# Late stages with four output rows whole and four by token halves, and a following projection with six chunks by halves

## The chip, the cores and the metric

The kernel runs on one core of one Trainium2 chip. The metric is the device time of the program in microseconds (us), lower is better. The two kernels differ only in the order in which work is issued, in a few waits, in which PSUM banks are used and in one small operation that goes to another engine. The engines are TensorE (PE), VectorE (DVE), ScalarE (ACT), GpSimd (POOL) and SyncE (SP), which issues most transfers.

## The reference

Two transformer-like networks follow each other, on 512 tokens of width 1024 (the first one also has 256 context tokens). The second network, where nearly all of the change lies, is for each of two layers `l`:

```
x = x + 0.5 * rms_norm(swiglu_2(rms_norm(x, pre0), gate1, up1, down1), post0)     # "a{l}"
h = rms_norm(x, pre1) ; p = h @ w_in[l]                                           # "in{l}"
l == 0: mix = concat(block attention(p), gated linear recurrence(p)) @ w_out[0]   # "out0"
l == 1: mix = (b * causal_conv3(c * xt)) @ w_out[1]   with b, c, xt = thirds of p # "out1"
x = x + rms_norm(mix, post1)
x = x + 0.5 * rms_norm(swiglu_2(rms_norm(x, pre2), gate2, up2, down2), post2)     # "b{l}"
swiglu_2(h, wg, wu, wd) = (silu(h @ wg) * (h @ wu)) @ wd      # inner width 2816
rms_norm(x, g) = x * rsqrt(mean(x * x over the width) + 1e-6) * g
```

The first network ends with x + g_f * swiglu(...) and a final norm. Every `rms_norm` needs the sum of squares over the whole width before anything can be scaled by it.

## The kernel before

**Layout.** Activations lie with the width on the 128 partitions, in 8 chunks (`NC`) of 128, and the 512 tokens (`SEQ`) along the free axis. Each product is made of three matmuls in fp32r (`te_product`, L459): high part of the weights times high part of the activations, high times low, low times high. Weights come as panels of 8 x 128 rows by 256 columns (1 MB), that is two output chunks. A panel lands in one of two `raw` buffers (`sp_panels`, L376: the transfer of panel n waits until the low part of panel n-2 has been made). `ac_split` (L395) copies it to its high part WH on ScalarE, `ve_split` (L402) subtracts for the low part WL on VectorE; TensorE waits for WL. WH and WL have four slots, freed when the last product with that panel is done (`B.mark(("panel", ...))`).

**Order.** Each engine runs one list of instructions in the order in which the code emits it. There is no planner: who is late is decided by these lists and by the semaphore waits in them (B and T count TensorE's results, V those of VectorE, A those of ScalarE, H and L the high and low panels). `SPLITS` (L101) says at which step of which stage a panel is split.

**Stages.** A feed-forward block has an up projection and a down projection in three groups of 8, 8 and 6 inner chunks. The last down projection of a block, and the out projection, are "late" stages (`te_late`, L510; `LATE`: ff1.down2, a0.down2, out0, b0.down2, a1.down2, out1, b1.down2). The one that follows each of the first six is a "wide" stage (`te_wide`, L465: a0.up0, in0, b0.up0, a1.up0, in1, b1.up0). Between them lies a boundary with two norms: the norm of the result (`before`), added to x, and the norm of the new x (`stage`). The second one's root is not needed for the products, since it is a factor per token: it is multiplied in when the wide stage's results leave PSUM (RN, L2453, L2538).

**The boundary before the change.** `te_late` makes all 8 output chunks for the first 256 tokens (half 0), then all 8 for the other 256 (half 1). In half 1, ahead of chunk 2, four one-column matmuls (`te_part`, L531) add up the squares of half 0 over the partitions. ScalarE takes the root (`ac_half_root`, L2215), VectorE inverts it (`ve_half_inverse`), and ahead of chunk 3 `te_spread` (L539) spreads it over the partitions. `te_wide` makes chunks 0 to 3 for half 0, input chunk by input chunk, then for half 1; chunks 4 and up are made for all 512 tokens. The parts and spreads of the other root halves lie between these products. `ve_boundary` (L2277) and `ac_boundary` (L2238) are the matching lists of VectorE and ScalarE: for each output chunk the result (L2386), its square on ScalarE (L2228) and the sum of squares on VectorE (L2235); for each chunk of x `start` (L2365), `x` (L2371), the high part on ScalarE (L2338) and the low part (L2347), then square and sum for the second norm. Three panels of the wide stage (`late[0]` to `late[2]`) are split in half 1 of the late stage.

**PSUM banks.** Wide chunk m goes to bank `place(m)` (L132): 0 to 3 for chunks 0 to 3, 4 and 7 for chunks 4 and 5, then m % 2. So chunk 8 needs bank 0 back from chunk 6, and chunk 9 needs bank 1 back from chunk 7. In an up projection chunk 2c is a gate and chunk 2c+1 its factor. VectorE does `gated(c)` (L2447, reads chunk 2c), ScalarE its silu, VectorE multiplies by RN (L2483) and by chunk 2c+1 (`hidden`, L2487), ScalarE copies the high part (L2427), VectorE makes the low part (L2458). For the first two pairs `first_two` (L2461) does this at once.

**in0 and in1.** Beside in0's chunk 8 TensorE makes the recurrence's gates, for which VectorE must have made `lru_x` (L2644 to L2647). In in1's last eight chunks VectorE does the short convolution (`ve_short_conv`, L2557): product, one scaled copy (L2563), two multiply-adds (L2566), product (L2569), and the low part for out1 (L2555).

Of the kernel before, what the change touches and what calls it, by code (L numbers as in the profile page):

```python
# [126 lines left out]
TOKEN_HALVES = [slice(0, SEQ // 2), slice(SEQ // 2, SEQ)]  # L127
# [4 lines left out]
def place(m):  # L132

    return {4: 4, 5: 7}.get(m, m if m < 4 else m % 2)
# [41 lines left out]
def program(nc, xT, cvec, cols, panels, ada_panels, w_four, lru_gates, mats, rope1, rope2, dft_x, dft_c, masks,  # L176
# [168 lines left out]
    def emit(te, ac, ve, gp, sp):  # L345
# [119 lines left out]
        def te_wide(name, stage, n, XH, XL, evac, before, beside=None):  # L465

            p0 = FIRST[name]
            for h, cols in enumerate(TOKEN_HALVES):
                for k in range(NC):
                    if h == 0 and k == 2:  # L470
                        te_part(before, 1)
                    if h == 0 and k == 4:
                        te_spread(before, 1)
                    if h == 1 and k == 1:
                        te_part(stage, 0)
                    if h == 1 and k == 4:
                        te_spread(stage, 0, 1)
                    te.wait_ge(*V[(stage, "XL", k, h)])
                    for m in range(4):
                        if h == 0 and k == 0:  # L480
                            te.wait_ge(*L[p0 + m // 2])
                            wait_bank(m)
                        t = te_product(m, slot_of(p0 + m // 2), m % 2, k, XH, XL, cols, NC - 1)
                        if h == 1 and k == NC - 1:
                            B.up(t, (name, m))
                            if m % 2:
                                B.mark(("panel", p0 + m // 2))
                            evac(m, place(m))
            te_part(stage, 1)
            for m in range(4, 2 * n):  # L490
                te.wait_ge(*L[p0 + m // 2])
                if beside:
                    beside(m)
                wait_bank(place(m))
                for k in range(NC):
                    t = te_product(place(m), slot_of(p0 + m // 2), m % 2, k, XH, XL, slice(0, SEQ), NC - 1)
                B.up(t, (name, m))
                if m == 4:
                    te_spread(stage, 1, 1)
# [6 lines left out]
        def late_bank(m, h):  # L506

            return (2, 3, 4)[(m + 1) % 3] if h else place(m)

        def te_late(name, nk, XH, XL, ready, evac, before):  # L510

            p0 = FIRST[name]
            for h, cols in enumerate(TOKEN_HALVES):
                for m in range(NC):
                    if h == 1 and m == 2:
                        te_part(before, 0)
# [1721 lines left out]
        def ac_boundary(before, producer, result, stage, high, store=None):  # L2238
# [25 lines left out]
            for c in (6, 7):  # L2264
                chunk(c, 0)
# [842 lines left out]
```

## Time and profile before

| | |
|---|---|
| median of 3 runs | 3903.14 us (3898.26 to 3911.97) |
| the profiled execution's own time | 3898.4 us |
| its span | 3897.1 us |
| TensorE busy | 3699.9 us, 95% of the span |
| VectorE, ScalarE busy | 1835.7 us, 1193.6 us |
| mean granted TensorE clock | 0.968 of full speed |
| HBM | 87 GB/s over the span |

A row of the timeline has start, length, engine, line, operation and shapes. The idle time ahead of it and what ended that idle time stand in brackets. Times count from the span's start. Lengths of matmuls are modelled and overlap, so their pace is read from starts or from the length of a run divided by its count.

### The profile page before, as it was taken

The page shows a single profiled execution, that of the slowest core. Times are in us where ns is not written, and L with a number is a line of the kernel's source. Part 1 is how long each engine was busy: PE and PEld are TensorE (multiplying, and loading weights), DVE is VectorE, ACT ScalarE, POOL GpSimd, SP SyncE. Part 2 cuts the span into 40 slices and gives each one's busy share as a digit, 9 for nine tenths or more (in the row PEclk, how much of TensorE's full clock was granted, in tenths as well). Part 3 has the DMA queues.
Part 4 walks back from the last instruction along what each step waited for, and adds up shares of the span by engine and source line. Part 5 has one row for each costly group of instructions (what it writes and reads, how often), then busy time and mean ns, then how long its engine had stood idle before and what let it go on. Part 6 is the DMA issues. An engine that isn't in the chain of part 4 may idle for free.

```text
span 3897.1 us, 50698 instructions
## 1 busy us (share of the span) xinstructions
PE 3699.9 (95%) x21622; PEld 3099.5 (80%) x21622; DVE 1835.7 (47%) x2667; ACT 1193.6 (31%) x1684; POOL 144.5 (4%) x122
## 2 busy tenths in 40 slices
PE   7989889999999888999999999799999999999998
PEld 5866778888887567888888887588888888888887
DVE  4125654222253375433554467664446444566445
ACT  3125243111132253322432233442224223324222
POOL 0000310000000011000000002000000000000000
PEclk9999799999999987999999999899999999999999
DMA  6414201111121100222322222122222222312221
GB/s 259 162 61 174 78 33 66 65 61 62 62 76 65 61 2 33 93 95 95 114 101 97 97 88 76 44 87 98 97 87 98 98 97 87 108 65 99 97 97 65
DMA packets 49358, 341.30 MB, mean 88 GB/s; under 512 B 5568, under 2 KB 7776, under 8 KB 9456
## 3 DMA queue, kind: packets, MB, share of 16 engines
q1 hardware_dynamic: 41616, 301.09, 21.5%
q0 software_dynamic: 5216, 34.88, 2.3%
q8 instruction: 173, 2.83, 0.3%
q10 hardware_dynamic: 2304, 2.10, 0.2%
q14 instruction: 49, 0.40, 0.0%
HBM read 335.95 MB, written 2.10 MB: 87 GB/s over the span
## 4 chain that ended last, share of the span: by engine, by line
PE 84%; DVE 7%; ACT 3%; issue 3%; DMA 1%; POOL 1%; DVEq 0%; SPq 0%; ACTq 0%; POOLq 0%
PE PS L428 48%; PE PS L461 18%; PE PS L430 7%; PE PS L1189 2%; PE PS L1205 1%; DVE WL L405 1%; PE PS L1244 1%; ACT WH L400 1%; PE PS L1777 1%; DVE nmax_a L1339 1%; PE PS L1486 1%; PE PS L741 1%; PE PS L1219 1%; PE PS L811 1%; DMA ada_start<-in_ada_panels 0%
## 5 line engine op out<-in xcount | busy, mean ns | idle before, releaser
L405 DVE TENSOR_TENSOR WL<-raw,WH 128x2048 fp32r<-128x2048 f32 x260 | 595.2, 2291 | 298.7 <-ACT WH L400 298.7
L400 ACT ACTIVATE WH<-raw 128x2048 fp32r<-128x2048 f32 x260 | 494.9, 1906 | 543.8 <-PE PS L428 346.6
L428 PE MATMUL PS<-XH_ff,WH 128*128 128x512 f32 x640 | 249.7, 390 | 0.7 <-DVE GA_ff L2161 0.7
L428 PE MATMUL PS<-XH_ff,WL 128*128 128x512 f32 x640 | 249.6, 390 | 0.0
L428 PE MATMUL PS<-XL_ff,WH 128*128 128x512 f32 x640 | 249.6, 390 | 0.0
L2180 DVE TENSOR_TENSOR GA_ff<-PS,GA_ff 128x512 f32<-128x512 f32 (+1 forms) x63 | 36.0, 599 | 319.6 <-PE PS L430 212.2
L428 PE MATMUL PS<-XH_a,WH 128*128 128x512 f32 x448 | 174.3, 389 | 0.0
L428 PE MATMUL PS<-XL_a,WH 128*128 128x512 f32 x448 | 174.3, 389 | 0.0
L428 PE MATMUL PS<-XH_a,WL 128*128 128x512 f32 x448 | 174.3, 389 | 0.0
L428 PE MATMUL PS<-XH_b,WH 128*128 128x512 f32 x448 | 174.3, 389 | 0.0
L428 PE MATMUL PS<-XL_b,WH 128*128 128x512 f32 x448 | 174.3, 389 | 0.0
L428 PE MATMUL PS<-XH_b,WL 128*128 128x512 f32 x448 | 174.3, 389 | 0.0
L461 PE MATMUL PS<-XHq,WH 128*128 128x512 f32 (+1 forms) x416 | 155.5, 374 | 2.8 <-DVE U2b L2538 1.8
L461 PE MATMUL PS<-XHq,WL 128*128 128x512 f32 (+1 forms) x416 | 149.8, 360 | 0.0
L461 PE MATMUL PS<-XLq,WH 128*128 128x512 f32 (+1 forms) x416 | 149.6, 360 | 0.0
L428 PEld LDWEIGHTS PS<-XH_ff,WH 128*128 128x128 f32 x640 | 119.9, 187 | 26.6 <-DVE WL L405 1.1
L428 PEld LDWEIGHTS PS<-XH_ff,WL 128*128 128x128 f32 x640 | 119.9, 187 | 25.7
L428 PEld LDWEIGHTS PS<-XL_ff,WH 128*128 128x128 f32 x640 | 119.9, 187 | 25.4
L2038 DVE SCALAR_TENSOR_TENSOR X<-PS,mod,X 128x512 f32<-128x512 f32 x88 | 54.5, 650 | 167.5 <-PE PS L430 113.2
L461 PE MATMUL PS<-XH_a,WH 128*128 128x512 f32 (+1 forms) x320 | 114.8, 359 | 7.4 <-DVE RS L2453 6.8
L461 PE MATMUL PS<-XH_b,WH 128*128 128x512 f32 (+1 forms) x320 | 113.4, 354 | 6.8 <-DVE RS L2453 6.8
L2136 ACT ACTIVATE HH_ff<-GA_ff 128x768 fp32r<-128x768 f32 (+1 forms) x44 | 32.5, 740 | 283.2 <-DVE GA_ff L2180 281.1
(454 smaller groups left out, 9188.7 us busy)
## 6 DMA issues: line engine op xcount, KB each, us to landing
raw<-in_panels SPq DMA_DIRECT2D x260, 1024.0 KB, 4.8
ada_at<-in_ada_panels SPq DMA_DIRECT2D x24, 1024.0 KB, 4.8
ada_win<-in_ada_panels POOLq DMA_DIRECT2D x18, 1024.0 KB, 5.1
ada_start<-in_ada_panels POOLq DMA_DIRECT2D x6, 1024.0 KB, 18.1
FX<-in_dft_x POOLq DMA_DIRECT2D x2, 2048.0 KB, 8.4
X<-in_xT SPq DMA_DIRECT2D x4, 768.0 KB, 11.3
out<-X ACTq DMA_DIRECT2D x16, 128.0 KB, 1.8
rope<-in_rope POOLq DMA_DIRECT2D x2, 768.0 KB, 10.6
```

Of the source, the lines that this page charges most:

```text
L400: H.up(ac.activation(WH[s].rearrange("p k n -> p (k n)"), raw[:, n % 2, :], ACT.Copy), n)
L405: L.up(ve.tensor_tensor(WL[s].rearrange("p k n -> p (k n)"), raw[:, n % 2, :], WH[s].bitcast(F32).rearrange("p k n -> p (k n)"), ALU.subtr ...
L428: t = te.matmul(PS[:, j, :], lhsT, x[:, k, 0:SEQ], start=st, stop=end)
L430: t = te.matmul(PS[:, 2 + j, 0:CTX], lhsT, x[:, k, SEQ:TOK], start=st, stop=end)
L461: t = te.matmul(PS[:, to, cols], w[s][:, k, j * P:(j + 1) * P], x(k)[:, cols], start=k == 0 and q == 0, stop=k == last and q == 2)
L741: t = te.matmul(PS[:, at + j, :], lhsT, x[:, k, 0:SEQ], start=st, stop=end)
L811: t = te.matmul(PS[g, 4 + m % 2, 0:2 * P], cv[:, k, :], ring[:, k, :], start=k < 4, stop=k >= 4, skip_group_check=True)
L1189: m = te.matmul(PS[:, 2 * h + a // BANK, 0:min(BANK, nk - a)], Q(c, h, q0), K(c, h, k0 + a, min(BANK, nk - a)), start=True, stop=True)
L1205: m = te.transpose(to, b["PB"][h][:, kt * P:(kt + 1) * P], EYE)
L1219: te.matmul(PS[r, to, 2 * P:4 * P], cv[:, k, :], b["at_ada"][g % 2][:, k, :], start=k < 4, stop=k >= 4, skip_group_check=True)
L1244: te.matmul(PS[rows(h), to, 0:P], Vt(c, h, k0 // P + kt), b["PT"][g % 2][h][:, kt * P:(kt + 1) * P], start=kt == 0, stop=kt == nk // P - 1 ...
L2038: t = ve.scalar_tensor_tensor(X[:, m, a:b], PS[:, 2 * q + j, 0:b - a], mod[:, l, m + g_col, q:q + 1], X[:, m, a:b], ALU.mult, ALU.add)
```

## The change

The products and results are the same; the order is not.

- **Late stage.** Output chunks 0 to 3 are made for all 512 tokens at once. Chunks 0 and 1 run through all inner chunks but the last, then take the last one. Chunks 4 to 7 are made for half 0, then for half 1. The part of half 0's root stands ahead of (5, half 1), its spread ahead of (6, half 1), and ScalarE's root behind the square of (5, half 1). The panels late[0] and late[1] are split behind (4, half 0) and (6, half 0), late[2] behind chunk 0 of x, half 0 (on VectorE behind all of half 0).
- **Wide stage.** Chunks 0 to 5 are made by halves: half 0 of chunks 0 to 3, then of 4 and 5; in half 1 chunks 0 to 3 run through all input chunks, then 4, then the part of the second norm for all tokens, then 5, then the spread. Part and spread of half 1 of the first norm stand ahead of input chunks 3 and 7 of half 0. The second norm's squares and sums are made on 512 tokens at once, during half 1, and its root in one piece.
- **Banks.** Chunk 6 goes to bank 5, so chunk 8 gets bank 0 back from chunk 0's reader, and chunk 9 bank 1 still from chunk 7's. Both halves of the first norm's spread use bank 6.
- **Up projections.** `gated(2)` stands right behind `first_two`.
- **in1.** The scaled copy of the convolution moves from VectorE to ScalarE (`ac_tap`), and VectorE makes the previous chunk's low part while it waits.

The core of the diff; removed bodies are those printed above.

```diff
-TOKEN_HALVES = [slice(0, SEQ // 2), slice(SEQ // 2, SEQ)]
+PARTS = [slice(0, SEQ // 2), slice(SEQ // 2, SEQ), slice(0, SEQ)]
+WHOLE = 2
...
 def place(m):

-    return {4: 4, 5: 7}.get(m, m if m < 4 else m % 2)
+    return {4: 4, 5: 7, 6: 5}.get(m, m if m < 4 else m % 2)
+
+
+def late_bank(m, h):
+
+    return m if h == WHOLE else ((4, 7, 0, 1), (2, 3, 4, 7))[h][m - 4]
+
+
+def early_part(m, h):
+
+    return WHOLE if m < 4 else h
...
         def te_wide(name, stage, n, XH, XL, evac, before, beside=None):

             p0 = FIRST[name]
...
+
+            def opened(m):
                 te.wait_ge(*L[p0 + m // 2])
                 wait_bank(place(m))
+
+            def closed(t, m):
                 B.up(t, (name, m))
                 if m % 2:
                     B.mark(("panel", p0 + m // 2))
                 evac(m, place(m))
+
+            for k in range(NC):
+                if k == 3:
+                    te_part(before, 1, 5)
+                if k == NC - 1:
+                    te_spread(before, 1)
+                te.wait_ge(*V[(stage, "XL", k, 0)])
+                for m in range(4):
+                    if k == 0:
+                        opened(m)
+                    te_product(place(m), slot_of(p0 + m // 2), m % 2, k, XH, XL, PARTS[0], NC - 1)
+            for m in (4, 5):
+                opened(m)
+                for k in range(NC):
+                    te_product(place(m), slot_of(p0 + m // 2), m % 2, k, XH, XL, PARTS[0], NC - 1)
+            for k in range(NC):
+                te.wait_ge(*V[(stage, "XL", k, 1)])
+                for m in range(4):
+                    t = te_product(place(m), slot_of(p0 + m // 2), m % 2, k, XH, XL, PARTS[1], NC - 1)
+                    if k == NC - 1:
+                        closed(t, m)
+            for m in (4, 5):
+                for k in range(NC):
+                    t = te_product(place(m), slot_of(p0 + m // 2), m % 2, k, XH, XL, PARTS[1], NC - 1)
+                closed(t, m)
+                if m == 4:
+                    te_part(stage, WHOLE, 6)
+            te_spread(stage, WHOLE)
+            for m in range(6, 2 * n):
+                opened(m)
+                if beside:
+                    beside(m)
+                for k in range(NC):
+                    t = te_product(place(m), slot_of(p0 + m // 2), m % 2, k, XH, XL, PARTS[WHOLE], NC - 1)
+                closed(t, m)
...
         def te_late(name, nk, XH, XL, ready, evac, before):

             p0 = FIRST[name]
...
+
+            def products(m, h, ks):
+                if ks[0] == 0:
                     te.wait_ge(*L[p0 + m // 2])
+                    wait_bank(late_bank(m, h))
+                for k in ks:
+                    if m == 0:
+                        ready(k)
+                    t = te_product(late_bank(m, h), slot_of(p0 + m // 2), m % 2, k, XH, XL, PARTS[h], nk - 1)
+                if ks[-1] == nk - 1:
                     B.up(t, (name, m, h))
+                    if m % 2 and h:
                         B.mark(("panel", p0 + m // 2))
+                    evac(m, h, late_bank(m, h))
+
+            for m in (0, 1):
+                products(m, WHOLE, range(nk - 1))
+            for m in (0, 1):
+                products(m, WHOLE, [nk - 1])
+            for m in (2, 3):
+                products(m, WHOLE, range(nk))
+            for m in range(4, NC):
+                products(m, 0, range(nk))
+            for m in range(4, NC):
+                if m == 5:
+                    te_part(before, 0, 5)
+                if m == 6:
+                    te_spread(before, 0)
+                products(m, 1, range(nk))
...
+        def te_part(name, h, to):
             te.wait_ge(*V[(name, "SS", h)])
+            wait_bank(to)
+            for j in quarters(h):
+                t = te.matmul(PS[:, to, j:j + 1], SS[:, j * P:(j + 1) * P], one[:], start=True, stop=True)
             T.up(t, (name, "part", h))
+            bank(to, A, name, "root", h)
+
+        def te_spread(name, h):
+
+            wait_bank(6)
             te.wait_ge(*V[(name, "inv", h)])
+            for j in quarters(h):
+                t = te.transpose(PS[:, 6, j * P:(j + 1) * P], RC[:, j:j + 1].broadcast_to([P, P]), EYE)
             T.up(t, (name, "bc", h))
+            if h == WHOLE:
+                bank(6, A, name, "RS")
+            else:
+                bank(6, V, "rooted", name, h)
...
+            def own(m):
+                if m % 2 == 0:
+                    for q in SPLITS[FIRST[producer] + m // 2]:
+                        ac_split(q)
...
                     high(c, h)
+                    if h:
+                        ac_half_square(stage, c, WHOLE, X[:, c, :])
+            for m in range(4):
+                own(m)
+                result(m, WHOLE)
+            for m in range(4, NC):
+                own(m)
+                result(m, 0)
+                if late and m in (4, 6):
+                    ac_split(late[m // 2 - 2])
+            for m in range(4, NC):
+                result(m, 1)
+                if m == 5:
+                    ac_half_root(before, 0)
+                if m == 6:
+                    chunk(0, 0)
+                    if late:
+                        ac_split(late[2])
+            for c in range(1, NC):
+                chunk(c, 0)
+                if c == 3:
+                    ac_half_root(before, 1)
+            for c in range(NC):
+                chunk(c, 1)
+            if not store:
+                for q in entering(stage):
+                    ac_split(q)
+                ac_half_root(stage, WHOLE)
+                ac.wait_ge(*T[(stage, "bc", WHOLE)])
+                A.up(ac.activation(RN[:], PS[:, 6, :], ACT.Copy), (stage, "RS"))
...
+                if late and h and c >= 2:
+                    ve_half_sum(stage, c - 1, WHOLE)
...
+            for m in range(4):
+                own(m)
+                result(m, WHOLE)
+                if m >= 2:
+                    ve_half_sum(before, m - 1, WHOLE)
+            for m in range(4, NC):
+                own(m)
                 result(m, 0)
+                ve_half_sum(before, m - 1, early_part(m - 1, 0))
+                if late and m in (4, 6):
+                    ve_split(late[m // 2 - 2])
             ve_half_sum(before, 7, 0)
+            for m in range(4, NC):
                 result(m, 1)
+                if m > 4:
                     ve_half_sum(before, m - 1, 1)
+                if m == 5:
                     ve_half_inverse(before, 0)
+                if m == 6:
                     ve.wait_ge(*T[(before, "bc", 0)])
+                if m >= 6:
+                    chunk(m - 6, 0)
             ve_half_sum(before, 7, 1)
+            for c in range(2, NC):
+                chunk(c, 0)
+                if c == 4:
+                    ve_half_inverse(before, 1)
+            V.mark(("rooted", before, 0))
+            low(7, 0)
             if late:
                 ve_split(late[2])
             ve.wait_ge(*T[(before, "bc", 1)])
             for c in range(NC):
                 chunk(c, 1)
+            V.mark(("rooted", before, 1))
+            low(7, 1)
             if late:
+                ve_half_sum(stage, 7, WHOLE)
                 for q in entering(stage):
                     ve_split(q)
+                ve_half_inverse(stage, WHOLE)
                 ve.wait_ge(*A[(stage, "RS")])
...
                         if m == 0:
                             first_two()
+                            gated(2)
                     elif j == 0:
-                        gated(c)
+                        if g or m > 4:
+                            gated(c)
                         ve.wait_ge(*A[(up, "silu", c)])
...
-            ac_gemm(name, (10, 12)[l], lambda m, j: ac_half_conv(m - 2 * NC) if l and m >= 2 * NC else None,
+            ac_gemm(name, (10, 12)[l], lambda m, j: (ac_tap(m - 2 * NC), ac_half_conv(m - 2 * NC)) if l and m >= 2 * NC else None,
...
                     ve_short_conv(b, name, m - 2 * NC, b["y"][j])
-                    if m > 2 * NC:
-                        ve_half_conv(m - 2 * NC - 1)
...
+        def ac_tap(c):
+            b = mix2[1]
+            ac.wait_ge(*V[("in1", "gated", c)])
+            if c >= 2:
+                ac.wait_ge(*V[("in1", "conv", c - 2)])
+            A.up(ac.activation(b["y"][c % 2][:], b["U"][c + 2 * NC], ACT.Identity, scale=col("c_conv", c + 2 * NC)),
+                 ("in1", "tap", c))
...
-            V.up(ve.tensor_tensor(cx, cx, U[c + NC], ALU.mult))
-            ve.wait_ge(*V.now())
-            V.up(ve.tensor_scalar(y[:], cx, col("c_conv", c + 2 * NC), None, ALU.mult))
+            V.up(ve.tensor_tensor(cx, cx, U[c + NC], ALU.mult), (name, "gated", c))
+            if c:
+                ve_half_conv(c - 1)
+            ve.wait_ge(*A[(name, "tap", c)])
             for back in range(1, 3):
-                ve.wait_ge(*V.now())
+                if back > 1:
+                    ve.wait_ge(*V.now())
```

## Rows read from the trace of the kernel before

**Rows 1.** The page: the chain that ended last, share of the span by engine.

```profile
PE 84%; DVE 7%; ACT 3%; issue 3%; DMA 1%; POOL 1%; DVEq 0%; SPq 0%; ACTq 0%; POOLq 0%
```

**Rows 2.** Timeline of TensorE, boundary b0.down2 to a1.up0.

```profile
2901.35 0.28 PE L461 MATMUL PS<-HH_b,WH 128*128 128x256 f32 x1
...
2926.58 0.40 PE L546 MATMUL PS<-M,RC 128*128 128x128 f32 x2 [0.25 <-DVE RC L2222]
...
2943.86 0.61 PE L535 MATMUL PS<-one,SS 128*128 128x1 f32 x4 [2.38 <-DVE SS L2235]
...
2972.84 0.38 PE L546 MATMUL PS<-M,RC 128*128 128x128 f32 x2
...
2992.98 0.49 PE L461 MATMUL PS<-XH_a,WH 128*128 128x512 f32 x1 [3.42 <-DVE RS L2453]
```

**Rows 3.** Chain of waits in order of time: start, length, what ran, how many.

```profile
2034.50 239.37 PE PS L428 x1056
...
2903.68 20.07 PE PS L461 x165
...
2944.46 4.40 PE PS L461 x24
...
2992.98 45.39 PE PS L461 x192
```

**Rows 4.** A window: busy time (count) by engine, PEclk the granted clock, DMA.

```profile
2945.60:2948.80 3.20, 3.20 (x17) 3.20 (x16) 3.17 (x7) 0.82 (x2) 0.00 (x0) 0.50 0.02 5
```

**Rows 5.** Timeline of VectorE, same boundary.

```profile
2923.78 0.42 DVE L2386 TENSOR_TENSOR Y_b<-PS,Y_b 128x256 f32<-128x256 f32 x1 [1.73 <-PE PS L461]
...
2928.07 2.29 DVE L405 TENSOR_TENSOR WL<-raw,WH 128x2048 fp32r<-128x2048 f32 x1
...
2943.72 0.47 DVE L2365 SCALAR_TENSOR_TENSOR YS<-Y_b,C,PS 128x256 f32<-128x256 f32 x1
...
2944.57 0.48 DVE L2347 SCALAR_TENSOR_TENSOR XL_a<-X,C,XH_a 128x256 fp32r<-128x256 f32 x1
2944.97 0.41 DVE L2235 TENSOR_TENSOR SS<-SS,SQ 128x256 f32<-128x256 f32 x1
2945.30 0.15 DVE L2222 RECIPROCAL RC<-RC 128x2 f32<-128x2 f32 x1
```

**Rows 6.** Timeline of ScalarE, same boundary.

```profile
2924.67 1.28 ACT L2217 ACT_TABLE_LOAD   x1
2925.97 0.26 ACT L2217 ACTIVATE RC<-PS,eps 128x2 f32<-128x2 f32 x1
2926.13 1.91 ACT L400 ACTIVATE WH<-raw 128x2048 fp32r<-128x2048 f32 x1
```

**Rows 7.** Timeline of ScalarE and VectorE behind the second root, a1.up0.

```profile
2973.26 0.60 ACT L2275 ACTIVATE YS<-PS 128x512 f32<-128x512 f32 x1 [3.74 <-PE PS L546]
...
2980.15 4.49 DVE L405 TENSOR_TENSOR WL<-raw,WH 128x2048 fp32r<-128x2048 f32 x2 [1.12 <-ACT WH L400]
...
2992.15 0.68 DVE L2453 TENSOR_TENSOR RS<-PS,YS 128x512 f32<-128x512 f32 x1
...
2994.68 0.69 DVE L2487 TENSOR_TENSOR RS<-PS,RS 128x512 f32<-128x512 f32 x1 [0.45 <-DVE RS L2483]
```

**Rows 8.** The page, transfers: operation, count, size, median us to landing.

```profile
raw<-in_panels SPq DMA_DIRECT2D x260, 1024.0 KB, 4.8
```

**Rows 9.** Timeline of TensorE: out0's first spread, then out1's start.

```profile
2551.79 0.38 PE L546 MATMUL PS<-M,RC 128*128 128x128 f32 x2
...
3457.31 0.38 PE L461 MATMUL PS<-XHr,WH 128*128 128x256 f32 x1 [2.48 <-DVE WL L405]
...
3466.16 0.58 PE L461 MATMUL PS<-XHr,WH 128*128 128x256 f32 x1 [4.12 <-DVE XLr L2555]
```

**Rows 10.** Timeline of VectorE: beside in0, and the last of the kernel.

```profile
2356.92 2.32 DVE L2647 SCALAR_TENSOR_TENSOR lru_x<-U,C,lru_x 128x511 f32<-128x511 f32 x3
...
3894.84 0.43 DVE L2371 TENSOR_TENSOR X<-X,YS 128x256 f32<-128x256 f32 x1
```

More of the change, by code:

```diff
@@ L512, in te_late @@
             p0 = FIRST[name]
[L513 to L516, printed above, removed]
-                    if h == 1 and m == 3:
-                        te_spread(before, 0)
-                    te.wait_ge(*L[p0 + m // 2])
-                    to = late_bank(m, h)
-                    wait_bank(to)
-                    for k in range(nk):
-                        if h == 0 and m == 0:
-                            ready(k)
-                        t = te_product(to, slot_of(p0 + m // 2), m % 2, k, XH, XL, cols, nk - 1)
+            def products(m, h, ks):
+                if ks[0] == 0:
+                    te.wait_ge(*L[p0 + m // 2])
+                    wait_bank(late_bank(m, h))
[4 more added lines that the diff above has]
+                if ks[-1] == nk - 1:
@@ L534, in te_part @@
-            for j in (2 * h, 2 * h + 1):
-                t = te.matmul(PS[:, 5, j:j + 1], SS[:, j * P:(j + 1) * P], one[:], start=True, stop=True)
+            wait_bank(to)
+            for j in quarters(h):
+                t = te.matmul(PS[:, to, j:j + 1], SS[:, j * P:(j + 1) * P], one[:], start=True, stop=True)
             T.up(t, (name, "part", h))
-            bank(5, A, name, "root", h)
-        def te_spread(name, h, pre=0):
-            to = 6 if pre else 6 + h
-            if not (pre and h):
-                wait_bank(to)
+            bank(to, A, name, "root", h)
@@ L2200, in ve_last_result @@
         def ve_last_result(m, h):
-            cols, down = TOKEN_HALVES[h], "ff1.down2"
+            cols, down = PARTS[h], "ff1.down2"
             ve.wait_ge(*B[(down, m, h)])
@@ L2279, in ve_boundary, with own @@
             late = SPLITS["late", FIRST[producer]]
+            def own(m):
+                if m % 2 == 0:
+                    for q in SPLITS[FIRST[producer] + m // 2]:
+                        ve_split(q)
             def chunk(c, h):
@@ L2324, in ve_boundary @@
                 chunk(c, 1)
-                if c == 5 and late:
-                    ve_half_inverse(stage, 0)
-            end(1)
+            V.mark(("rooted", before, 1))
+            low(7, 1)
             if late:
-                ve_half_inverse(stage, 1)
+                ve_half_sum(stage, 7, WHOLE)
                 for q in entering(stage):
                     ve_split(q)
+                ve_half_inverse(stage, WHOLE)
                 ve.wait_ge(*A[(stage, "RS")])
@@ L2344, in low @@
             def low(c, h):
-                cols = TOKEN_HALVES[h]
+                cols = PARTS[h]
                 ve.wait_ge(*A[(stage, "XH", c, h)])
@@ L2383, in result @@
             def result(m, h):
-                Y, cols, down = ffn[name]["Y"], TOKEN_HALVES[h], f"{name}.down2"
+                Y, cols, down = ffn[name]["Y"], PARTS[h], f"{name}.down2"
                 ve.wait_ge(*B[(down, m, h)])
```

120 lines of the change are left out of this document (20 added, 100 removed).

## The prediction

> **What bounds the kernel now.** I read the chain of waits first. TensorE holds 84% of it and VectorE 7% [rows 1], so what moves the end is TensorE's own work and the times at which it waits. Next I read TensorE's pace. A 512-token matmul takes 239.37 / 1056 = 0.2267 us and a 256-token one 20.07 / 165 = 0.1216 (start to start 0.1207) [rows 3], so two halves cost 0.0147 us more than one whole. Then I looked for its waits. The boundary from b0.down2 to a1.up0 is typical, and I work in it, with t counted from 2901.35, the late stage's first matmul. TensorE waits 0.25 us for the first root, 2.38 for the sum of squares and 3.42 for gated(3) [rows 2]. Behind the 2.38 wait the granted clock is 0.50, that is 1.2 GHz in place of 2.4 [rows 4]. There 24 matmuls take 4.40 us, not 2.9 [rows 3], so such a stretch costs some 1.5 us. The same happens behind the 3.42 wait: 192 matmuls take 45.39 us where 192 x 0.2267 is 43.5 [rows 3], so chunk 8 takes 7.35 us for 5.45. These waits are what the change could win. All other time in the boundary is work of TensorE.
>
> **TensorE's work.** A late stage with 6 inner chunks makes 4 x 18 matmul pairs whole. That saves 72 x 0.0147 = 1.06 us, five times; the two out stages have 96 pairs and save 1.41 each: 8.1 in all. Each of six wide stages makes 48 pairs by halves that were whole: 6 x 0.7 = 4.2 lost. Net gain 3.9. By the Trainium skill (TensorE: Matmul & The Clock Gate, Back-to-back issue gap) a warm matmul takes N/2.4 + 2.5 ns, so a pair of halves would cost only 2.5 ns extra and the net would be 0.7 us. The trace has 14.7 ns, and the trace decides.
>
> **The late stage, step by step.** Chunks 0 to 3 whole: 72 x 0.2267 = 16.3. No wait for the last inner chunk is left (before: some 0.5). Half 0 of chunk 4 ends at 18.5, of chunk 7 at 25.0, (4, half 1) at 27.15. The part then needs half 0's full sum. What VectorE must do from 18.7 on, in its order:
> - result of 4 and the 512-wide sum of chunk 3 (some 0.34 + 0.60): 19.6;
> - WL of late[0]. ScalarE starts its WH only behind the square of (4, half 0), at 19.5, and takes 1.9 [rows 6]. WL takes 2.2 to the next start (start 2928.07 [rows 5]). Done at 23.6, with the result of 5 queued behind it;
> - results of 5 and 6 and two sums, to 25.0; WH of late[1] 25.1 to 27.0; WL to 29.2;
> - result and square of 7, two sums: 30.5.
>
> So TensorE waits 27.15 to 30.55: **3.4 us**, new, in the four boundaries whose late stage has 6 inner chunks and late panels. In out0 and out1 a chunk half takes 2.9 us and the part comes at 36.2, when the sum (36.1) is just there. b1.down2 has no late panels.
>
> The spread has lost its cover. Before, ScalarE's root came behind the square of (1, half 1), which was done when the part was issued, and 18 matmuls ran meanwhile. From the result's start (2923.78, 0.2 behind TensorE's end) over table load and root to the spread at 2926.58 it took 3.0 us from TensorE's end [rows 2, 5, 6], and 0.25 was left to wait. Now the root stands behind the square of (5, half 1), whose products are the very ones that ran meanwhile. So all **3.0 us** are waited, in five stages; 2.8 in out0 (ScalarE reads PSUM itself) and 1.4 in out1 (no table load there). By the Trainium skill (ScalarE: Activation LUTs, What ACT_TABLE_LOAD costs) a switch costs a 1.38 us drain beside the 1.28 us load, which would make this wait 4.4 and the total some 8 us more. Here the root starts 1.30 behind the load's start [rows 6], so I keep 3.0.
>
> The late stage ends at 33.7 + 0.5 + 3.4 + 3.0 = 40.7, before at 36.3.
>
> **The wide stage.** VectorE takes result 7, sum, chunk 1 of x and low(0) before TensorE can start: start and x 0.85, low 0.40, sum 0.33 (starts 2943.72 to 2945.30 [rows 5]). 2.3 us of wait, and 0.4 more at input chunk 4 behind the root. This replaces the 2.38 wait. Half 0 with six chunks ends at 61.7. VectorE's half 1 now costs 1.85 a chunk (its sum on 512 tokens), ends at 69, and TensorE needs its last chunk at 71.8: hidden, 3 us to spare. Half 1 ends at 79.8, spread at 80.0, RN at 81.05. Before, chunk 6 began at 77.1 (spread 2972.84 plus chunk 5) and RN was there at 72.5. From here chunk 6 is **2.95 us later**.
>
> **Behind the root, up projections.** Chunks 6, 7, 8 run from RN - 1.0 to RN + 15.4; bank 5 has removed the 3.42 wait of chunk 8. But chunk 9 needs bank 1, so hidden(3). Before, the two WL splits end at RN + 10.8 [rows 7]. Then gate and hidden of pair 2, 12.2; its high copy, 12.9; the next panel can be issued only when the first of these WL is done (8.5) and takes 4.8 [rows 8], so WH 13.5 to 15.4, WL 17.65, gated(3) there, and hidden(3) ends 3.2 behind gated(3)'s start (2992.15, and 2994.68 + 0.69 [rows 7]): RN + 20.8. A wait of **5.4 us** takes the place of 3.42, one chunk later, and the clock falls behind it as before. Chunk 10 starts at 81.05 + 20.8 + 7.4 = 109.2; before at 91.6 (2992.98) + 7.4 + 5.45 = 104.1 to 104.5. b0 to a1: +5.1. From here on both are the same.
>
> **The other boundaries,** by the same walk:
> - ff1 to a0: x there needs no start (0.4 less a chunk), +4.0.
> - a0 to in0: +2.95, and beside chunk 8 the first `lru_x` is ready at RN + 13.1 (2356.92 plus three 0.77 steps, RN 2346.2 [rows 10]) where TensorE now comes at RN + 9.9: +3.2, and 1.7 for the clock.
> - a1 to in1: +2.95.
> - out0 to b0: late stage 48.2 for 46.8 (spread at 2551.79 had no wait [rows 9]), 1.8 in the first input chunks, 0.7 in halves, then as above: +5.8.
> - out1 to b1: in1's convolution loses 0.52 and gains 0.67 a chunk, but the low part (0.61) moves into that wait: 0.3 us a pair of chunks, 1.2 with the last low part. And out1 has 42 whole matmuls (9.5 us) to do where it waited 4.12 with 18 small ones done (3457.31 to 3466.16 [rows 9]): 6.6 to 7.9 won, 4.2 lost as in out0: -3.0.
> - b1 to the end: VectorE has one chunk of half 0 done when the products end, not five: 7 + 8 chunks at 0.85 and three small steps from 37.3 give 51.4; before 3895.27 is 47.3 [rows 10]: +4.1.
>
> Sum: 4.0 + 6.15 + 5.8 + 5.1 + 2.95 - 3.0 + 4.1 = 25.1, and 1.7 for in0's clock. For the clock in the late stages I bound: 0 if it stays at 2.4 GHz; if it falls behind both new waits as behind the 2.38 one, 2.2 and 4.5 us of work double in part, some 2.8 us in four boundaries and 3.3 in the other three: 14.5. I take 9, since in this boundary both waits over 2 us were followed by such a stretch, though not each of its microseconds falls on work. Total +36 on 3898.4 = **3934 us**. The profiled execution is 4.7 us below the median of the runs (3903.1), within their spread, so I leave it.
>
> **The rivals.**
> - *The clock falls behind every new wait, once more at the wide stage's start:* for it speak rows 4. All 14.5 and some 5 more: 3945 to 3948. Chance 0.17.
> - *The sum is there in time.* If ScalarE's WH starts earlier than I read, the 3.4 us waits go in four boundaries (13.6) and half the clock's share (4.5): 3916. Against it: ScalarE's list has the split behind the square. Chance 0.12.
> - *Faster, by chunk 9's wait.* It decides in the up projections: if hidden(3) came before TensorE's RN + 15.4, three waits of 5.4 and three slow stretches of 2 (22) go. With the sum in time too (18) and the late clock untouched (4.5): 3889. It needs both WL splits to be no longer ahead of pair 3 on VectorE, and the panel not to wait 4.8 us; rows 7 and 8 speak against it. Chance 0.09.
>
> **How the numbers follow.** Forecast 3934, chance 0.62; by itself it spans 3922 to 3943. The range takes in the two middle rivals: 3908 to 3950. A measurement of this kernel can tell 0.3% (12 us) from no change, so the bounds are 3891 and 3915. Faster 0.06, same 0.11, slower 0.83.
>
> **What would show it.** In the profile after: TensorE waiting some 3 us for a VectorE sum (line of L2235) ahead of each late part but in the out stages and b1.down2; some 3 us for the reciprocal ahead of each late spread, 1.4 in out1; some 5 us for hidden(3) in three up0 stages, none ahead of chunk 8; out1 with no 4 us wait; the last x some 14 us behind the last product. The prediction is wrong if the parts come without a wait, or if the late stages take under 37 us.

## The result: slower by 1.1%, and where the 45 us went

After, 3951.55 us (median of 4 runs, 3935.47 to 3955.71); before, in runs beside it, 3904.13 (3898.26 to 3911.97). The ratio is 1.0113, with a 95% interval of 1.0078 to 1.0147. Forecast were 3934 and a range of 3908 to 3950. A second measurement of the same kernel, told below, gave 3947.5 against 3903.3: 1.0106 (1.0089 to 1.0124). So the direction was right and the size was not: 44 to 47 us slower, not 30 to 36.

The profiled execution of after took 3955.39 us, its span is 3954.1, before 3897.1. Not all of these 57 us belong to the change. The first late stage, ff1.down2, is the first place that it touches, and its first matmul stands at 1897.65 in before and here, in TensorE's timeline of after, 11.6 us later:

```profile
1909.27 0.39 PE L472 MATMUL PS<-HH_ff,WH 128*128 128x512 f32 x1
```

I therefore compare from that matmul to the end. In the windows view (busy time and count by engine, then the granted clock) these are before and after:

```profile
1897.60:3897.10 1999.50, 1926.65 (x10173) 1644.70 (x10172) 1045.46 (x1503) 635.67 (x882) 25.95 (x19) 0.98 0.25 90
```

```profile
1909.30:3954.10 2044.80, 1933.31 (x9909) 1640.52 (x9907) 1035.26 (x1406) 633.05 (x800) 25.96 (x19) 0.97 0.25 88
```

The change costs 2044.8 - 1999.5 = **45.3 us**. TensorE's busy time rose by only 6.7 of them, VectorE's fell by 10.2; the rest is TensorE standing still. (The 6.7 are a net figure: by the clock records of the two traces, 80.0 us of TensorE's work in this stretch ran at a granted clock of 0.50, against 60.0 before, while the work itself got a little shorter, as forecast.) The view of waits says for what. A row has the line that waits, what it waits for, us in total, times, and the longest. Both lists leave out the rows under 1 us and those of the attention and of in1's convolution (rinv_m, PB_m, PT_m, U2b), which come to 23.9 us before and 24.1 after. TensorE's other waits in that stretch, before:

```profile
PE PS L461 <- DVE RS L2453: 13.7, 4, 3.4
PE PS L535 <- DVE SS L2235: 10.8, 5, 2.4
PE PS L461 <- DVE WL L405: 4.9, 6, 2.5
PE PS L461 <- DVE XLr L2555: 4.9, 2, 4.1
PE PS L546 <- DVE RC L2222: 2.0, 6, 0.6
```

and after:

```profile
PE PS L472 <- DVE RS L2534: 20.6, 4, 6.2
PE PS L577 <- DVE RC L2256: 18.0, 7, 2.9
PE PS L568 <- DVE SS L2269: 15.4, 5, 3.5
PE PS L472 <- DVE XLq L2392: 4.7, 4, 2.1
PE PS L577 <- DVE X L2416: 4.1, 1, 4.1
PE PS L472 <- DVE XL_a L2392: 4.0, 3, 2.1
PE PS L2638 <- DVE lru_x L2702: 3.1, 1, 3.1
PE PS L472 <- DVE XL_b L2392: 2.5, 4, 1.0
PE PS L472 <- DVE WL L416: 2.4, 1, 2.4
PE PS L472 <- DVE XLr L2608: 1.3, 1, 1.3
```

The lists sum to 36.3 and 76.1 us (with before's 2.0 of small waits for hidden low parts, 38.3). That is 37.8 of the 45.3. In the second list RC (the reciprocal that the spread needs) is the new wait of the late spread, SS the sum ahead of the late part and the end's, XLq, XL_a and XL_b the wide stage's start, RS the hidden(3) that chunk 9 needs, and X the last spread of the kernel. In the page's chain TensorE still holds 84%:

```profile
PE 84%; DVE 6%; ACT 4%; issue 3%; DMA 1%; POOL 1%; SPq 0%; DVEq 0%; ACTq 0%; POOLq 0%
```

The boundary of the forecast, b0.down2 to a1.up0, is the answer to [rows 2] (TensorE's timeline, t from 2937.92):

```profile
2937.92 0.39 PE L472 MATMUL PS<-HH_b,WH 128*128 128x512 f32 x1
...
2968.48 0.27 PE L568 MATMUL PS<-one,SS 128*128 128x1 f32 x1 [3.29 <-DVE SS L2269]
...
2975.08 0.66 PE L577 MATMUL PS<-M,RC 128*128 128x128 f32 x2 [2.83 <-DVE RC L2256]
...
2984.18 0.39 PE L472 MATMUL PS<-XH_a,WH 128*128 128x256 f32 x1 [2.09 <-DVE XL_a L2392]
...
3021.35 0.47 PE L472 MATMUL PS<-XH_a,WH 128*128 128x512 f32 x1
...
3044.15 0.77 PE L472 MATMUL PS<-XH_a,WH 128*128 128x512 f32 x1 [6.21 <-DVE RS L2534]
```

Part at 30.6 (forecast 30.55), spread at 37.2, wide stage at 46.3, chunk 6 at 83.4 where the walk without the clock had 80.05 and before had 77.1. The 3.4 us between come for the most part from the clock, as the windows show (all of late stage and halves, then one stretch in it):

```profile
2937.92:3021.35 83.43, 74.97 (x530) 71.19 (x528) 47.29 (x88) 29.48 (x46) 0.00 (x0) 0.94 0.17 64
2970.05:2980.30 10.25, 7.42 (x36) 7.16 (x36) 1.60 (x6) 2.19 (x4) 0.00 (x0) 0.50 0.13 53
```

Behind the part's wait the granted clock is 0.50, 1.2 GHz, for over 10 us, and 7.42 us of TensorE's work lie in it. Its 256-column matmuls start 0.213 us apart there, not 0.1207 as at full clock, so 0.43 of that work is lost: 3.2 us. (The waits were 0.6 us shorter than in the walk and the rest of the work some 0.8 us longer.) In before the window of 3.2 us behind its one such wait was slow throughout [rows 4]; the whole stretch there held 3.4 us of work.

What made the two waits, on VectorE and then ScalarE, is as the walk had it [rows 5, 6 for before]:

```profile
2959.31 2.29 DVE L416 TENSOR_TENSOR WL<-raw,WH 128x2048 fp32r<-128x2048 f32 x1 [1.70 <-ACT WH L411]
...
2964.89 2.29 DVE L416 TENSOR_TENSOR WL<-raw,WH 128x2048 fp32r<-128x2048 f32 x1 [1.95 <-ACT WH L411]
...
2968.00 0.43 DVE L2269 TENSOR_TENSOR SS<-SS,SQ 128x256 f32<-128x256 f32 x1 [0.15 <-ACT SQ L2262]
...
2974.77 0.17 DVE L2256 RECIPROCAL RC<-RC 128x2 f32<-128x2 f32 x1 [1.73 <-ACT RC L2251]
```

```profile
2972.75 0.42 ACT L2262 ACTIVATE SQ<-Y_b 128x256 f32<-128x256 f32 x1 [3.54 <-DVE Y_b L2431]
2973.18 1.28 ACT L2251 ACT_TABLE_LOAD   x1
2974.48 0.26 ACT L2251 ACTIVATE RC<-PS,eps 128x2 f32<-128x2 f32 x1
```

Two WL splits stand ahead of half 0's last sum; and the square of (5, half 1) stands ahead of the table load and the root.

### The profile page after: what moved, and what is told of

The parts are those of the page before. It is cut to its first block, busy times and chain, and to the rows that moved or that the text cites. A ratio compares the mean times of both kernels' runs of the same rounds, so it can differ in the third digit from the quotient of the medians.

```text
span 3954.1 us, 49912 instructions
## 1 busy us (share of the span) xinstructions
PE 3718.5 (94%) x21358; PEld 3097.3 (78%) x21358; DVE 1826.5 (46%) x2570; ACT 1191.1 (30%) x1602; POOL 144.0 (4%) x122
## 4 chain that ended last, share of the span: by engine, by line
PE 84%; DVE 6%; ACT 4%; issue 3%; DMA 1%; POOL 1%; SPq 0%; DVEq 0%; ACTq 0%; POOLq 0%
PE PS L439 47%; PE PS L472 18%; PE PS L441 7%; PE PS L1220 2%; ACT WH L411 1%; PE PS L1236 1%; PE PS L1275 1%; DVE nmax_a L1370 1%; PE PS L1517 1%; PE PS L1808 1%; DVE WL L416 1%; PE PS L772 1%; PE PS L842 1%; POOL U L1742 1%; DMA raw<-in_panels 1%
## 5 line engine op out<-in xcount | busy, mean ns | idle before, releaser
L472 PE MATMUL PS<-XH_a,WH 128*128 128x256 f32 (+1 forms) x352 | 119.6, 340 | 15.0 <-DVE RS L2534 11.0
L472 PE MATMUL PS<-XH_b,WH 128*128 128x256 f32 (+1 forms) x352 | 119.3, 339 | 12.2 <-DVE RS L2534 9.6
L439 PE MATMUL PS<-HH_ff,WL 128*128 128x512 f32 x304 | 120.7, 397 | 0.0
```

What stands on the lines that cost most here:

```text
L439: t = te.matmul(PS[:, j, :], lhsT, x[:, k, 0:SEQ], start=st, stop=end)
L472: t = te.matmul(PS[:, to, cols], w[s][:, k, j * P:(j + 1) * P], x(k)[:, cols], start=k == 0 and q == 0, stop=k == last and q == 2)
```

## The experiments

Each kernel was timed beside the kernel before. The profile gives a second number, from one execution: the time from ff1.down2's first matmul to the end ("the tail"; 1999.5 before, 2044.8 after), free of the first part, which no edit touches. It still holds the attention, which no edit touches either. In 14 profiled executions that first matmul stands anywhere from 1893.4 to 1913.8.

**Root early.** Theory A: each wait is a term of its own. Theory B: what the spread saves is lost at the wide stage's start.

```diff
 ScalarE:   for m in range(4, NC):
+               if m == 5:
+                   ac_half_root(before, 0)
                result(m, 1)
-               if m == 5:
-                   ac_half_root(before, 0)
 (VectorE:  ve_half_inverse likewise ahead of result(5, 1))
```

> The kernel after, with root and inverse of half 0 put ahead of the result of chunk 5's second half on ScalarE and VectorE; nothing else. Theory A (each new wait is a term of its own, and what it costs goes when its cause goes): root some 2.0 us and inverse 2.2 us behind the part, which is when the products of chunk 5 end, so the spread waits of 3.1 us in five down2 stages, 2.8 in out0 and 1.4 in out1 fall below 0.3 each: 19 us less, and 0 to 7 more by the clock; 3926 to 3932. Theory B (VectorE's queue sets the wide stage's start whatever the spread does): the wide stage's wait of 2.25 us grows by what the spread saves, under 5 us in all: 3947 or more.

Measured: 3936.33 us, ratio 1.0075 (1.0052 to 1.0099); tail 2022.7, 22.1 less than after. Its waits for the reciprocal:

```profile
PE PS L577 <- DVE RC L2256: 0.2, 1, 0.2
```

in place of 18.0 in 7 times. The wide starts wait as before (XLq 4.7, XL_a 4.0, XL_b 2.6), so B falls. The tail is as A has it; the median misses A's range, 3926 to 3932, by 4 us, and the profiled execution, 3917.6, was the quickest of its seven.

**Split early.** Theory A: two WL splits hold up the sum. Rival C: the chain of squares and additions does.

```diff
             for m in range(4):
                 own(m)
                 result(m, WHOLE)
+                if late and m >= 2:
+                    ac_split(late[m - 2])
             for m in range(4, NC):
                 own(m)
                 result(m, 0)
-                if late and m in (4, 6):
-                    ac_split(late[m // 2 - 2])
 (VectorE: the same with ve_split, behind the sum)
```

> The kernel after, with the splits of the next stage's first two panels put behind the results of chunks 2 and 3 (whole) in place of behind chunks 4 and 6, half 0. Theory A: half 0's sum is no longer behind two WL splits, so the part's wait of 3.4 to 3.7 us goes in four late stages: 14 us less, and up to 12 more by the clock; 3926 to 3938. Rival C (the sum itself, a square and an addition per chunk in a chain, is what comes late): the wait stays over 2 us, 3945 or more.

Measured: 3918.87 us, 1.0052 (1.0029 to 1.0075); tail 2019.5, 25.3 less than after. The waits for a sum, 15.4 in 5 after, are

```profile
PE PS L568 <- DVE SS L2269: 4.2, 2, 2.2
```

Three of the part's four waits are gone. The fourth, in ff1.down2, is 2.2 us for 3.5: there a third split, the stage's own, stands behind chunk 2 and all are pushed back by one (the last WL starts at 1918.54, just ahead of the result of chunk 4). The 2.0 is the end's. So C falls, A holds in three stages of four; the median is 7 us below A's range of 3926 to 3938. Of the 25.3 us, 11.2 are these waits. TensorE's busy time is 18.0 us lower (1915.35 for 1933.31) with the same instructions: work that had run at 1.2 GHz. Together that is more than 25.3, since the attention's waits grew by 3 us; of its work, 12.4 us ran at a granted clock of 0.50 in this execution and 25.1 in that of after.

**Chunk 9 in another bank.** Theory A: it waits for its bank alone. Rival D: VectorE is behind, and the wait moves on.

```diff
+def up_place(m):
+    return {9: 2, 10: 3}.get(m, place(m))
 (te_wide, gated and hidden use it in the up0 stages)
```

> The kernel after, with chunks 9 and 10 of the up0 stages in banks 2 and 3, not 1 and 0. Theory A: the four waits for hidden(3) ahead of chunk 9 (4.95, 4.95, 6.37, 5.01 us) go, 21 us, and some 8 by the clock: 3920 to 3931. Rival D (VectorE is behind in these stages, so the wait only moves to chunk 10, 11 or 12): under 8 us less, 3943 or more.

Measured: 3919.13 us, 1.0034 (1.0018 to 1.0050); tail 2017.5, 27.3 less. The median is 1 us below A's range. The row for RS, 20.6 us after, is not among its waits, and of the other rows listed above none grew by more than 0.1 (the attention's rows again grew by 3 us): D falls.

**All three edits.** Rival E: waits hide each other.

> The three edits of the other kernels of this call together. Theory A, terms that add: 19 + 14 + 21 = 54 us of waits and 10 to 25 of clock: 3872 to 3888, faster than the kernel before by 0.4 to 0.8%. Rival E (waits that hide each other): the sum of the three is not reached by 15 us or more: 3895 or more.

Measured: 3871.88 us, **0.9931** (0.9902 to 0.9960), faster than before. The tail:

```profile
1893.90:3864.90 1971.00, 1905.13 (x9909) 1618.96 (x9907) 1033.89 (x1406) 633.12 (x800) 25.97 (x19) 0.99 0.26 91
```

73.8 us less than after; the three alone make 22.1 + 25.3 + 27.3 = 74.7. The terms add, and E falls. They take away 20.6 + 17.0 + 11.2 = 48.8 us of waits, and TensorE's busy time falls by 28.2 (1933.31 to 1905.13) though it runs the same instructions: that is the clock. Not all of it belongs to the edits. From in0's first matmul to out0's, where no edit reaches but through the clock, TensorE's busy time went from 182.4 to 177.1 us and the time from 210.3 to 207.9. Outside it the edits win 71.4 us in all, the three alone 23.7 + 23.0 + 25.0 = 71.7, and the fall of the busy time is 22.9.

**Waits filled.** To part the clock from the waits: TensorE gets work to do in them.

```diff
+        def te_fill(s, XH, n):
+            wait_bank(6)
+            for i in range(n):
+                te.matmul(PS[:, 6, :], WH[s][:, 0, 0:P], XH(0), start=True, stop=True)
 late stage:  + te_fill(slot_of(p0 + 2), XH, 14) ahead of te_part, + 12 ahead of te_spread
 up0 stages:  + te_fill(slot_of(p0 + 4), XH, 20) ahead of chunk 9
```

> The kernel after, with extra matmuls into the free bank 6 (their results are not used) issued just ahead of the waits: 14 of 512 columns ahead of the late part in four stages, 12 ahead of the late spread in five, 20 ahead of chunk 9 in the up0 stages; each lot is 0.2 to 1.9 us shorter than the wait it fills, so by itself it costs nothing. Theory F (the clock's share of the loss hangs on TensorE standing still): the 1.2 GHz stretches behind these waits go, b0.down2 to a1.down2 takes some 380 us for 385.9, and the whole 12 to 22 us less: 3929 to 3939. Rival G (the clock falls whatever TensorE does there): same stretches, 3946 or more.

Measured: 3931.25 us, 1.0061 (1.0026 to 1.0097).

```profile
1912.50:3937.50 2025.00, 1955.45 (x10105) 1655.91 (x10103) 1034.69 (x1406) 632.92 (x800) 25.91 (x19) 0.99 0.25 89
```

Tail 2025.0, 19.8 less than after, and more instructions. In b0.down2, over both filled waits, the granted clock is 1.00:

```profile
2959.20:2975.10 15.90, 13.71 (x88) 11.79 (x86) 8.04 (x17) 5.71 (x9) 0.00 (x0) 1.00 0.26 87
```

TensorE's 2.2 idle us in it are the wide stage's start, which is not filled. The edit makes no input ready earlier; it only keeps TensorE at work. G falls. The late stages, from their first matmul to the wide stage's (in b1.down2 to the end), take 42.97, 43.07, 43.06, 43.06 and 54.06 us in ff1, a0, b0, a1 and b1, and took 47.31, 46.04, 46.26, 46.26 and 56.68 in after: 16.3 us of the 19.8. The rest is mainly the clock behind chunk 9 (2.8 us of slow work for 15.7). What is left against before is 2025.0 - 1999.5 = 25.5 us.

**Before, with banks 2 and 3 for chunks 8 and 9** (the bank part alone, done without any wait for hidden(3)):

```diff
+    return {8: 2, 9: 3}.get(m, place(m))
```

> The kernel before, with chunks 8 and 9 of the up0 stages in banks 2 and 3, not 0 and 1; nothing else. Theory A: its waits of 3.42 us for gated(3) ahead of chunk 8 go in four stages, 13.7 us, and 4 to 8 by the clock; no wait for hidden(3) replaces them: 3882 to 3887. Rival D (VectorE is behind, the wait moves to a later chunk): 3897 or more.

Measured: 3885.46 us, 0.9956 (0.9936 to 0.9976); tail 1977.2, 22.3 less than before, and its row of 13.7 us for RS is gone. So the wait of chunk 8 was one for a bank, and moving chunk 6 to bank 5 handed it to chunk 9, where another free bank took it away too.

**Wide stage undone in part:** chunks 4 and 5 whole again, behind the four.

```diff
-            for m in (4, 5):        (half 0, ahead of half 1's loop)
-                opened(m)
-                ... PARTS[0]
             for m in (4, 5):
+                opened(m)
                 for k in range(NC):
-                    ... PARTS[1]
+                    ... PARTS[WHOLE]
```

> The kernel after, with chunks 4 and 5 of the wide stages run whole behind the four, as the kernel before has them: the six-chunk halves alone are undone. Theory A (the two chunks in half 0 are the cover for VectorE's half 1, 1.85 us a chunk against TensorE's 1.45): 0.7 us of TensorE won and up to 4 us of waits in half 1 for XL in each of six stages, less what the later root sum had waited: 0 to 20 us slower than after, 3952 to 3970. Rival H (the six-chunk order only costs): 4 to 10 us less than after, 3942 to 3947.

Measured: 3966.63 us, 1.0176 (1.0147 to 1.0205); tail 2063.7, 18.9 more than after. H falls. The waits for XL rise from 11.2 us in 11 to 20.5 in 34:

```profile
PE PS L472 <- DVE XLq L2389: 8.5, 14, 2.1
PE PS L472 <- DVE XL_a L2389: 6.0, 8, 2.1
PE PS L472 <- DVE XL_b L2389: 6.0, 12, 1.2
```

Given that the sum of half 1 now runs on 512 tokens, the six chunks by halves are what covers most of it; that part of the change earns its 4.2 us.

**Early start**, on top of the three edits:

```diff
 ScalarE and VectorE, second halves of the late stage:
+                if m >= 6:
+                    chunk(m - 6, 0)
                 result(m, 1)
-                if m >= 6:
-                    chunk(m - 6, 0)
 (VectorE: sums 6 and 7 behind chunk 2; ScalarE: chunk 1 ahead of result 7,
  the split of late[2] ahead of result 6)
```

> The kernel with all three edits (3871.9), and in the boundary chunks 0 and 1 of x put ahead of the late stage's results of chunks 6 and 7 (second half) on VectorE and ScalarE, the last two sums behind chunk 2. Theory A: the wait of 2.25 us at the wide stage's start and the 0.4 at its fourth chunk fall to under 1 together: 6 stages times 1.9, and 0 to 6 by the clock: 3854 to 3861. Rival B (the end of the sums is then late for the part at input chunk 3): 3868 or more.

Measured: 3867.57 us, 0.9916 (0.9888 to 0.9943). Of the starts' 11.3 us of waits 2.6 are left:

```profile
PE PS L477 <- DVE XLq L2400: 1.4, 4, 0.4
PE PS L477 <- DVE XL_a L2400: 0.7, 2, 0.4
PE PS L477 <- DVE XL_b L2400: 0.5, 2, 0.3
```

Tail 1964.8, only 6.2 less, and the median misses A's range of 3854 to 3861. More of it ran at 1.2 GHz (TensorE's busy time is up by 7.7), and the trace says where: from in0's first matmul to out0's this execution took 213.7 us, that of the three edits 207.9, with 28.6 us of the attention's work at a granted clock of 0.50 for 12.5. The edit changes nothing in the attention. Outside that stretch the early start is 12.0 us shorter, what A asked for; B's late sum does not show (the row for SS is 4.4 for 4.2). Both kernels once more:

> The fastest kernel so far once more, beside the one without its last edit, to tell the two apart. Theory A (the last edit is worth six waits of 2.25 us less what it adds): 3862 to 3868, 4 to 9 us under its neighbour. Rival: the two agree within 3 us.

> The kernel with the three edits once more, as the neighbour to compare with: 3868 to 3874.

Measured: 3875.76 us, 0.9916 (0.9893 to 0.9940), and 3868.82, 0.9921 (0.9897 to 0.9946); tails 1962.5 and 1970.7. By the tail the early start wins 6 to 8 us, outside in0 and the attention 10 to 12. The medians don't show it: 4 us less the first time, 7 us more the second, so that A's 3862 to 3868 was missed, and the rival's 3 us too. Its two profiled executions reached the first late stage at 1902.9 and 1913.8, the other's at 1893.9 and 1893.4, which would hide such a win; for the runs without a profile it is not shown. The two can't be told apart by the whole time.

**After, once more.**

> The kernel after, unchanged, once more, since 11.6 us of the profiled difference lie ahead of ff1.down2, in stages that the change does not touch. Theory P (those 11.6 us are two paces of the 512 and 256 column pairs, 0.347 and 0.353 us, that come and go with the execution): from ff1.down2's first matmul to the end 2040 to 2050 us again, against 1999.5 before, whatever the first part takes; median 3940 to 3952. Rival Q (something in the kernel after slows its first part): the first matmul of ff1.down2 at 1905 to 1913 again and every run over 3947.

Measured: 3947.50 us, 1.0106 (1.0089 to 1.0124); tail 2045.0 (2044.8 the first time), first matmul of ff1.down2 at 1904.9 in place of 1909.3. This bears P out as to the pace, which was 0.347 us a pair this time; but 188 us of the first part had a granted clock of 0.50, for 174 the first time, so its time stayed at the edge of Q's. Q's other sign, every run over 3947, did not come (3940.3 and 3942.2 are among the five). The tail repeats within 0.2 us.

**Before, with in1's convolution alone changed:**

```diff
-            V.up(ve.tensor_scalar(y[:], cx, col("c_conv", c + 2 * NC), None, ALU.mult))
+            (on ScalarE: ac_tap(c))
+            if c:
+                ve_half_conv(c - 1)
+            ve.wait_ge(*A[(name, "tap", c)])
```

> The kernel before with in1's convolution alone changed as in the change: first tap on ScalarE, low part of the chunk ahead in that wait. Theory A: VectorE needs 0.15 to 0.6 us a chunk less, so out1's waits for its chunks of the convolution (1.0 and 4.3 us in the profile of before) lose 1.2 to 4 us together, and nothing else moves: 3898 to 3903. Rival R (ScalarE's tap comes late, the wait for it takes the gain): no shorter waits, 3904 to 3908.

Measured: 3907.16 us, 1.0012 (0.9998 to 1.0026); tail 1999.3, before 1999.5. A falls, and the median lies in R's range. The waits at out1's start are what they were (XLr 5.0, before 4.9). VectorE's timeline says why: ahead of a convolution there now stands

```profile
3471.30 0.68 DVE L2561 TENSOR_TENSOR XLr<-U,XHr 128x512 fp32r<-128x512 f32 x1
3472.18 1.54 DVE L2574 SCALAR_TENSOR_TENSOR y<-U2b,C,y 128x511 f32<-128x511 f32 x2 [0.19 <-ACT y L2551]
...
3475.14 0.69 DVE L2561 TENSOR_TENSOR XLr<-U,XHr 128x512 fp32r<-128x512 f32 x1 [0.70 <-ACT XHr L2556]
```

the low part of 0.68 and a wait of 0.19, in place of a product of 0.49; and the last low part waits 0.70 for its high part.

## Why the prediction was right or wrong

By its own steps (waits as the profile gives them):

| step | forecast | measured |
|---|---|---|
| part waits for half 0's sum | 3.4, in four stages | 3.3 to 3.5 in four |
| spread waits for the root | 3.0 x 5, 2.8, 1.4 = 19.2 | 18.0 in 7 |
| wide stage's start | 2.3 + 0.4 | 2.09 + 0.26 here, 11.2 in six |
| chunk 9 for hidden(3) | 5.4 | 6.2 here, 20.6 in four |
| `lru_x` | 3.2 | 3.1 |
| out1's entry | 4.1 us wait gone | 1.3 left, 2.4 for WL |
| in1's convolution | 1.2 won | 0 |

**Right:** which waits come, why, and nearly the size of each. The undoing of each took its rows away (the part's in three stages of four), and of the rows listed above none grew by more than 0.5 us.

**Wrong: the clock's term.** I took 9 us for the late stages, within bounds of 0 and 14.5, and 1.7 beside in0: 10.7. By stretches of the kernel, from one stage's first matmul to the next one's (the last column is explained below):

| from, to | forecast without the late clock | measured | difference | clock in the late stage |
|---|---|---|---|---|
| ff1.down2, a0.down2 | +4.0 | +8.3 | 4.3 | 4.3 |
| a0.down2, out0 | +6.15 | +10.4 | 4.3 | 3.0 |
| out0, b0.down2 | +5.8 | +6.3 | 0.5 | 0 |
| b0.down2, a1.down2 | +5.1 | +9.6 | 4.5 | 3.2 |
| a1.down2, out1 | +2.95 | +6.4 | 3.4 | 3.2 |
| out1, b1.down2 | -3.0 | -3.1 | -0.1 | 0 |
| b1.down2, end | +4.1 | +7.6 | 3.5 | 2.6 |
| sum before rounding | 25.1 | 45.3 | 20.2 | 16.3 |

Beside the stretch in b0.down2 shown above, these are the late stages' stretches at a granted clock of 0.50 in after (ff1, a0 twice, a1, b1):

```profile
1939.23:1952.88 13.65, 9.92 (x45) 9.65 (x46) 2.33 (x7) 2.71 (x5) 0.00 (x0) 0.50 0.22 77
2324.94:2328.35 3.41, 3.41 (x18) 3.30 (x16) 0.00 (x0) 0.00 (x0) 0.00 (x0) 0.50 0.58 245
2331.76:2335.18 3.42, 3.42 (x18) 3.42 (x18) 0.00 (x0) 0.00 (x0) 0.00 (x0) 0.50 0.02 5
3355.76:3366.00 10.24, 7.41 (x36) 7.14 (x36) 1.37 (x5) 1.96 (x3) 0.00 (x0) 0.50 0.13 55
3929.20:3936.03 6.83, 5.93 (x28) 5.96 (x29) 1.52 (x5) 0.96 (x3) 0.00 (x0) 0.50 0.01 2
```

With b0's they hold 37.5 us of TensorE's work; 0.43 of it is lost, 16.3 us. The filled kernel, whose late stages have no such stretch, is shorter in these five stages by the same 16.3. So the late clock cost 16.3 us where I had put 9, more than my upper bound of 14.5. In ff1, a0, b0 and a1 it was 3.0 to 4.3 us where I had 2.8 at most, and every one of these stages had its slow stretch in full. I chose a share of 9 out of 14.5 by feel, and there the forecast failed.

The 1.7 us beside in0 did not come: no slow stretch stands behind the wait of 3.1 us for `lru_x`. The 4 us that are left in the differences are small errors of the walk and in the attention; I have not traced them one by one. That the filled kernel's 25.5 us over before stands so near the 25.1 of the sum is luck, since filling also spared slow work behind chunk 9, which the forecast had counted as equal to before's.

The time that came true is that of the first rival, "the clock falls behind every new wait", 3945 to 3948 at a chance of 0.17: 3898.4 + 45.3 = 3943.7 by the tail, 3947.5 and 3951.6 as measured. Its mechanism came true only in part. The clock fell around both late waits in ff1, a0, b0 and a1 and around the spread's in b1, but behind none of the six waits at the wide stage's start, which it had put at some 5 us, nor behind the spread's wait of 2.6 us in out0. [Rows 4] spoke for it with one stretch of 3.2 us; from a single wait per boundary in before I could not see what two waits 3 us apart would do. The forecast's own span, 3922 to 3943, missed both medians; of the range to 3950 the second lies within.

**A slip that cost nothing:** the rivals speak of three waits for hidden(3); there are four, as there were four of 3.42, and the sum had used all four. In1's convolution was 1.2 us of error, hidden by out1's entry coming out as a whole as forecast (b1.down2 3.1 us nearer to out1 than before, forecast 3.0).

**Not of the change:** 11.6 us of the profiled difference lie ahead of ff1.down2. There the pairs of 512 and 256 columns followed each other at 0.353 us in this execution and at 0.347 in before's, at a granted clock of 1.00 in both (stretch 600 to 1000). Both paces occurred for kernels whose code there is the same, and for after in its two profiles. What sets the pace stays open.

## What to carry to other kernels

When chunks are reordered so that a reduction ends later, list what its queue holds between the last input and the sum: here two panel splits and one square, moved by a few lines each, were worth 47 us by the tail. A wait's price is the wait and the slow work behind it; in this kernel taking away 48.8 us of waits cut TensorE's busy time by another 22.9 us outside in0 and the attention. Two waits 3 us apart shared one long slow stretch in three stages of four. A chunk that waits for a bank should be given a free one, not another chunk's.

## What the runs showed of the hardware that I had not expected

- Filling waits with matmuls whose results nobody reads won 19.8 us, 16.3 of them in the late stages: the granted clock stayed at 1.00 there, where it had been 0.50 around the waits.
- The clock does not fall behind every wait of a given length. In after it stayed at 1.00 behind waits of 2.6 us (out0's spread) and 3.1 us (`lru_x`); in before it was 0.50 behind waits of 2.4 us. The same wait of 2.1 us ahead of a1.up0 was followed by a slow stretch in one execution of the kernel with three edits and by none in the other. What decides it stays open.
- The attention, the same code throughout, had from 12.4 to 28.6 us of its work at a granted clock of 0.50 in the executions profiled, and in0 with it took 207.9 to 213.7 us (217.0 where the wide stage was undone). An edit worth several us elsewhere can hide in that.
- The paces 0.347 and 0.353 us of the 512 and 256 column pairs, in the same code at the same granted clock, worth some 12 us over the first network.
- Beyond that first part the executions repeat closely: the tail of after 2044.8 and 2045.0 us, of before and its twin with the other convolution 1999.5 and 1999.3.
